# The modulation bank of the second expert layer, computed between the two expert layers instead of in the mixer

## The diff under test

Bank 5 leaves the mixer stage: its four quarters go out of `PLAN` and out of the ring of four, so that five banks are left there, and the order of the banks becomes 0, 2, 3, 1, 4. Its four 2 MB pieces are loaded into the ring of half slots as items 48 to 51, after the 48 halves of layer 0 and ahead of the slot of the pooling weights, which becomes item 52. TensorE multiplies them after the last scatter of layer 0, in the place of four matmuls of `keep_clock` and ahead of the pooling bands. VectorE adds the bias and multiplies the gain after `norm_mod`; GpSimd clears two rows of banks, loads bias and gain before the norm's power, and sends the bank's columns and row to their places afterwards.

```diff
--- before.py
+++ after.py
@@ -93,11 +93,12 @@
 U_END = {p: max(n for n, u in enumerate(UNITS) if u[0] == p) + 1 for p in range(8)}
 U_EARLY = U_END[Q_A]
 
-MODS = (0, 2, 3, 5, 1, 4)
+MODS = (0, 2, 3, 1, 4, 5)
+MODS_A = MODS[:5]
 MPOS = {b: n for n, b in enumerate(MODS)}
 
-GAIN_BANKS = (2, 3, 5, 4)
-GAIN_PIECES = {2: (0, 2), 3: (2, 4), 5: (0, 2), 4: (0, 0)}
+GAIN_BANKS = (2, 3, 4, 5)
+GAIN_PIECES = {2: (0, 2), 3: (2, 4), 4: (0, 0), 5: (0, 2)}
 
 
 SPLIT_PROJ = (I_A, G_A, F_F, F_B)
@@ -108,8 +109,8 @@
 
 _m = "m"
 PLAN = [
-    [14, _m, 15, _m, 16, 17],
-    [18, _m], [19, _m], [20], [21], [22], [23, _m], [24, _m], [25], [26, _m], [27, _m], [28, 29], [_m, _m, _m, _m],
+    [14, 15, 16, 17],
+    [18], [19], [20], [21], [22], [23, _m], [24, _m], [25], [26, _m], [27, _m], [28, 29], [_m, _m, _m, _m],
 ]
 
 
@@ -120,7 +121,7 @@
             if what == _m:
                 stage[at] = ("mod", MODS[n // 4], n % 4)
                 n += 1
-    assert n == 4 * len(MODS)
+    assert n == 4 * len(MODS_A)
 
 
 number_quarters()
@@ -159,8 +160,9 @@
 N_MOE0 = len(RING_A)
 STAGES = ("g", "u", "d")
 M_LAYER = PAIRS * 2 * len(STAGES)
-M_POOL = M_LAYER
-N_M = 2 * M_LAYER + 1
+M_MOD, M_POOL = M_LAYER, M_LAYER + 4
+M_NEXT = M_POOL + 1
+N_M = M_NEXT + M_LAYER
 SLOT_A = {item: n for n, item in enumerate(RING_A)}
 
 NLEV = len(LEVELS) + 1
@@ -169,8 +171,8 @@
 
 ROWS = ((2, 0), (5, 1), (6, 2), (7, 3), (8, 0), (11, 1))
 EARLY_ROWS = 4
-EARLY_STORES = 5
-COLUMNS = ((4, 0), (3, 1), (10, 0), (9, 1))
+EARLY_STORES = 4
+COLUMNS = ((4, 0), (3, 1), (9, 1), (10, 0))
 OUT_AT = (8, 10, 12, 14)
 N_BIAS = 8
 PROJ_BANKS = (4, 5, 6)
@@ -263,8 +265,9 @@
         in_w = [(area(kb - 48, [F], mixer_split), area(kb - 46, [F], mixer_split)) for kb in (72.25, 80.25, 108.25)]
         xnl = area(84.25, [NT, D])
         cx = area(92.25, [NT, D])
-        gain_row = area(92.25, [3, F])
+        gain_row = area(92.25, [2, F])
         gate_gain = area(24, [F])
+        late_gain = modrow[:, 4, :]
         csil = small[:, 0:256].rearrange("p (k n) -> p k n", k=KC)
         modT = area(20, [16, 2])
         A1T = area(21, [KC, 2])
@@ -365,7 +368,7 @@
             sem("pool_u"), sem("pool_ps"), sem("pool_T"), sem("pool_Ta"), sem("pool_y"), sem("pool_h"))
 
         n_sq, n_ms, n_rstd, fin_out = sem("n_sq"), sem("n_ms"), sem("n_rstd"), sem("fin_out")
-        MODROW_ZERO, GAIN_ONES, ATD_ZERO, GATE_ONES = 1, 2, 3, 4
+        MODROW_ZERO, GAIN_ONES, ATD_ZERO, GATE_ONES, LATE_ZERO = 1, 2, 3, 4, 5
         NORM_MOE, NORM_POOL, NORM_LAST = (0, 2), 1, 3
 
 
@@ -445,18 +448,23 @@
             return 32 * sum(1 for x in range(m % MRING, m + 1, MRING) if x != M_POOL)
 
         def m_what(m):
-            l, r = (0, m) if m < M_POOL else (1, m - M_POOL - 1)
+            l, r = (0, m) if m < M_LAYER else (1, m - M_NEXT)
             return l, r // 6, STAGES[r % 6 // 2], r % 2
 
         def m_item(n, stage, half):
             l, pair = divmod(n, PAIRS)
-            return l * (M_LAYER + 1) + 6 * pair + 2 * STAGES.index(stage) + half
+            return l * M_NEXT + 6 * pair + 2 * STAGES.index(stage) + half
 
         def m_used(m, part=1):
+            if M_MOD <= m < M_POOL:
+                return mod_used, 4 * len(MODS_A) + m - M_MOD + 1
             if m == M_POOL:
                 return pool_y, 4
             l, pair, stage, _ = m_what(m)
             return MAIN[stage + "_done"], 2 * (l * PAIRS + pair) + part + 1
+
+        def mod_src(b, s):
+            return w_mod[b // 3, 256 * s:256 * s + 256, 2048 * (b % 3):2048 * (b % 3) + 2048]
 
         def moe_src(l, stage, at):
             w = {"g": w_gate, "u": w_up, "d": w_down}[stage]
@@ -493,8 +501,7 @@
                 if n >= RING:
                     sp.wait_ge(*used_a(n - RING))
                 if item[0] == "mod":
-                    _, b, s = item
-                    src = w_mod[b // 3, 256 * s:256 * s + 256, 2048 * (b % 3):2048 * (b % 3) + 2048]
+                    src = mod_src(*item[1:])
                 elif item[0] == "in":
                     src = w_in[0][:, item[1] * F:(item[1] + 1) * F]
                 else:
@@ -541,12 +548,17 @@
                 for part in range(2):
                     load_moe(m, part)
             overflow_moe(0)
+            for m in range(M_MOD, M_POOL):
+                sp.wait_ge(*m_used(m - MRING))
+                src = mod_src(MODS[-1], m - M_MOD)
+                for k in range(2):
+                    sp.dma_start(as_rows(m_slot(m), 2)[:, k, :], src[k * P:(k + 1) * P, :]).then_inc(m_loaded[m % MRING], 16)
             sp.wait_ge(*m_used(M_POOL - MRING))
             sp.dma_start(m_slot(M_POOL)[:, 0:8 * T].rearrange("p (g n) -> p g n", g=8),
                          w_pool[0].rearrange("g (c p) n -> p (g c) n", p=P)).then_inc(s_wpool, 16)
             sp.dma_start(m_slot(M_POOL)[:, 8 * T:16 * T].rearrange("p (t g n) -> p t g n", t=NT, g=4),
                          bands_d.rearrange("(t p) g n -> p t g n", p=P)).then_inc(s_wpool, 16)
-            for m in range(M_POOL + 1, N_M, 2):
+            for m in range(M_NEXT, N_M, 2):
                 for part in range(2):
                     load_moe(m, part)
             overflow_moe(1)
@@ -570,7 +582,10 @@
                     pe.wait_ge(mod_rows, MPOS[b])
                 n = SLOT_A[("mod", b, s)]
                 pe.wait_ge(loaded[n % RING], landed(n))
-                w = slot(n).rearrange("p (k j n) -> p k j n", k=2, j=4)
+                mod_products(s, slot(n))
+
+            def mod_products(s, weights):
+                w = weights.rearrange("p (k j n) -> p k j n", k=2, j=4)
                 for kk in range(2):
                     k = 2 * s + kk
                     for j in range(4):
@@ -720,7 +735,7 @@
 
             pe.wait_ge(merged, NLEV)
             pe.wait_ge(qt_ready, 1)
-            pe.wait_ge(mod_rows, 5)
+            pe.wait_ge(mod_rows, 4)
             for tt in range(NT):
                 if tt:
                     pe.wait_ge(*taken(len(UNITS) - 1))
@@ -770,8 +785,8 @@
                 last.then_inc(catT_ps, 1)
 
             pe.wait_ge(*taken(len(UNITS) - 1))
-            pe.wait_ge(mod_rows, 5)
-            pe.wait_ge(gain_done, 3)
+            pe.wait_ge(mod_rows, 4)
+            pe.wait_ge(gain_done, 2)
             def project_out(n):
 
                 nh, q = divmod(n, PARTS)
@@ -1015,7 +1030,11 @@
 
 
             pe.wait_ge(MAIN["sc_add"], 4 * PAIRS)
-            keep_clock(6, 4)
+            pe.wait_ge(mod_rows, len(MODS_A))
+            for q in range(4):
+                m = M_MOD + q
+                pe.wait_ge(m_loaded[m % MRING], m_landed(m))
+                mod_products(q, m_slot(m))
             pe.wait_ge(pool_u, NT)
             pe.wait_ge(s_wpool, 32)
             bands = m_slot(M_POOL)[:, 8 * T:16 * T].rearrange("p (t g n) -> p t g n", t=NT, g=4)
@@ -1029,6 +1048,7 @@
                 last.then_inc(pool_ps, 1)
             pe.wait_ge(pool_T, 1)
             pe.wait_ge(pool_Ta, 1)
+            pe.wait_ge(mod_rows, len(MODS))
             w = m_slot(M_POOL)[:, 0:8 * T].rearrange("p (g n) -> p g n", g=8)
             for tt in range(NT):
                 for gh in range(2):
@@ -1288,11 +1308,11 @@
 
             def moe(l):
                 load_table(ACT.Sigmoid)
-                act.wait_ge(s_col, 96 + 32 * l)
+                act.wait_ge(s_col, 64 + 64 * l)
                 act.wait_ge(s_stored, 16 * EARLY_STORES)
                 route(l)
-                act.wait_ge(s_col, 128)
-                act.wait_ge(s_stored, 16 * len(ROWS))
+                act.wait_ge(s_col, 96 + 32 * l)
+                act.wait_ge(s_stored, 16 * (EARLY_STORES + 1 + l))
                 go = experts(l)
                 with act.If(go > 0):
                     with act.Fori(0, MORE) as r:
@@ -1361,9 +1381,9 @@
                 if b in GAIN_BANKS:
                     n = GAIN_BANKS.index(b)
                     dve.wait_ge(mod_rows, MPOS[b] + 1)
-                    dve.wait_ge(s_gain, 48 if n < 3 else 64)
+                    dve.wait_ge(s_gain, 32 if n < 2 else 48)
                     V.scalar_tensor_tensor(modrow[:, b, :], modrow[:, b, :], cst[:, C_GROW + n:C_GROW + n + 1],
-                                           gain_row[:, n] if n < 3 else gate_gain, ALU.add,
+                                           gain_row[:, n] if n < 2 else gate_gain, ALU.add,
                                            ALU.mult).then_inc(gain_done, 1)
 
             mod_rows_out(0)
@@ -1790,10 +1810,10 @@
                 return go
 
             def moe(l):
+                dve.wait_ge(s_col, 64 + 64 * l)
+                route(l)
                 dve.wait_ge(s_col, 96 + 32 * l)
-                route(l)
-                dve.wait_ge(s_col, 128)
-                dve.wait_ge(s_stored, 16 * len(ROWS))
+                dve.wait_ge(s_stored, 16 * (EARLY_STORES + 1 + l))
                 if l:
                     dve.wait_ge(s_row, 16 * len(ROWS))
                 if l == 0:
@@ -1827,6 +1847,14 @@
             moe(0)
```

(44 more changed lines are left out.)

## The computation

```python
def adaln(cond, w, b):
    return jnp.split(jax.nn.silu(cond) @ w + b, 6, axis=-1)     # w: 1024 x 6144

for layer in range(DEPTH):                                      # 2
    sh1, sc1, g1, sh2, sc2, g2 = adaln(cond_l, w_mod[layer], b_mod[layer])
    u_l = modulate(rms_norm(h_l, norm1_g[layer]), sh1, sc1)
    ...                                                         # layer 0: even_mixer, layer 1: pool_mixer
    h_l = h_l + g1 * y_l
    h_l = h_l + g2 * grouped_moe(modulate(rms_norm(h_l, norm2_g[layer]), sh2, sc2),
                                 w_router, b_router, w_gate[layer], w_up[layer], w_down[layer])
return rms_norm(h_l, final_g)
```

## Where the time went without the edit

| what | value |
|---|---|
| median of 3 runs | 873.37 us (871.11 to 876.05) |
| the profiled execution's own time | 872.05 us |
| its span in the trace | 870.2 us |
| TensorE busy (PE) | 775.6 us, 89% of the span |
| VectorE busy (DVE) | 334.7 us, 38% |
| ScalarE busy (ACT) | 195.6 us, 22% |
| bytes moved | 285.91 MB, mean 329 GB/s |

### One profiled run, no edit

How to read it: one execution, slowest core, us unless ns; L and a number is a source line. 1 busy time by engine, 2 the same in 40 slices (tenths; PEclk the granted TensorE clock), 3 DMA queues, 4 the chain that set the end, 5 groups by cost and what they waited for, 6 DMA issues and landing times.

```text
span 870.2 us, 9520 instructions
## 1 busy us (share of the span) xinstructions
PE 775.6 (89%) x3911; PEld 406.6 (47%) x3911; DVE 334.7 (38%) x608; ACT 195.6 (22%) x352; POOL 69.9 (8%) x101
## 2 busy tenths in 40 slices
PE   1699999999998899899999889876989999999982
PEld 0376676657656675424335342324542434334331
DVE  2252436658604756513223221224721323233213
ACT  3123224323203553202112011101410112111101
POOL 3100000000162541000000000001100000000000
PEclk9899999999998999999999999998999999999996
DMA  9967757707658857999999999999839999999991
GB/s 350 412 229 295 287 232 290 288 2 290 271 74 287 53 196 275 419 422 421 420 421 421 421 423 421 421 411 419 360 117 423 421 421 421 421 421 421 422 375 49
DMA packets 50046, 285.91 MB, mean 329 GB/s; under 512 B 5136, under 2 KB 6216, under 8 KB 19280
## 3 DMA queue, kind: packets, MB, share of 16 engines
q1 hardware_dynamic: 46720, 277.89, 78.5%
q0 software_dynamic: 3056, 6.81, 5.2%
q10 hardware_dynamic: 224, 0.57, 0.2%
HBM read 284.16 MB, written 1.07 MB: 328 GB/s over the span
## 4 chain that ended last, share of the span: by engine, by line
PE 62%; DMA 12%; SPq 10%; DVE 9%; issue 3%; ACT 2%; POOL 1%; ACTq 0%; POOLq 0%; DVEq 0%
PE bank L904 17%; PE bank L932 10%; SPq L518 10%; DMA sb_ring<-in_w_up 7%; PE bank L577 4%; PE bank L663 3%; PE bank L660 3%; PE bank L635 3%; PE bank L636 3%; PE bank L637 3%; DMA sb_mixer_arena<-in_rpb 3%; DMA sb_ring<-in_w_mod 2%; PE bank L885 2%; PE bank L886 2%; PE bank L946 2%
## 5 line engine op out<-in xcount | busy, mean ns | idle before, releaser
L904 PE MATMUL bank<-sb_ring,sb_gathered 128*64 128x512 f32 x512 | 142.3, 595 | 8.8 <-DMA sb_ring<-in_w_up 6.3
L904 PE MATMUL bank<-sb_ring_b,sb_gathered 128*64 128x512 f32 x512 | 142.2, 595 | 6.3 <-DMA sb_ring_b<-in_w_up 2.7
L904 PEld LDWEIGHTS bank<-sb_ring,sb_gathered 128*64 128x64 f32 x512 | 44.1, 137 | 80.0 <-issue 70.2
L904 PEld LDWEIGHTS bank<-sb_ring_b,sb_gathered 128*64 128x64 f32 x512 | 44.1, 137 | 76.2 <-issue 71.3
L932 PE MATMUL bank<-sb_ring,sb_moe_arena 128*64 128x512 f32 x256 | 74.2, 624 | 4.1 <-ACT sb_moe_arena L1267 4.1
L932 PE MATMUL bank<-sb_ring_b,sb_moe_arena 128*64 128x512 f32 x256 | 70.8, 595 | 2.8 <-ACT sb_moe_arena L1267 2.8
L1741 DVE TENSOR_TENSOR sb_moe_arena<-sb_moe_arena,bank 128x512 f32<-128x512 f32 x16 | 17.3, 1079 | 124.8 <-PE bank L904 124.8
L1755 DVE SCALAR_TENSOR_TENSOR sb_moe_arena<-bank,sb_moe_arena 128x512 f32<-128x512 f32 x32 | 22.6, 747 | 111.0 <-PE bank L932 111.0
L577 PE MATMUL bank<-sb_ring,sb_small 128*32 128x512 f32 x384 | 48.7, 633 | 15.1 <-DMA sb_ring<-in_w_mod 15.1
L663 PE MATMUL bank<-sb_mixer_arena,sb_ring 128*128 128x256 f32 (+1 forms) x192 | 57.1, 451 | 0.0
L1263 ACT ACTIVATE sb_moe_split<-sb_moe_arena 128x1024 fp32r<-128x1024 f32 x16 | 16.9, 1057 | 140.0 <-DVE sb_moe_arena L1755 140.0
(11 more groups left out here) (240 smaller groups left out, 1079.6 us busy)
## 6 DMA issues: line engine op xcount, KB each, us to landing
sb_ring<-in_w_mod SPq DMA_DIRECT2D x24, 2048.0 KB, 12.5
sb_ring_b<-in_w_gate SPq DMA_DIRECT2D x32, 1024.0 KB, 19.2
sb_ring_b<-in_w_up SPq DMA_DIRECT2D x32, 1024.0 KB, 20.3
sb_ring<-in_w_down SPq DMA_DIRECT2D x32, 1024.0 KB, 26.4
sb_ring<-in_w_gate SPq DMA_DIRECT2D x32, 1024.0 KB, 24.6
sb_ring_b<-in_w_down SPq DMA_DIRECT2D x32, 1024.0 KB, 24.8
sb_ring<-in_w_up SPq DMA_DIRECT2D x32, 1024.0 KB, 25.3
sb_ring<-in_w_in SPq DMA_DIRECT2D x8, 2048.0 KB, 17.6
```

What stands on the lines that cost most here:

```text
L904: last = mm(bank[64 * e:64 * e + 64, :], xT[:, k, at:at + 64], w[e][:, k * F:(k + 1) * F], start=k == 0, stop=k == KC - 1, tile_position=( ...
```

## Forecast, written ahead of the run

TensorE was taken to bound the mixer, and the full in-order weight queue layer 1, after a chain of dependent steps from the bands. Sum: 873.4 - 3.7 + 6.6 + 0.6 = 876.9 us, with 870.5 to 882 in 8 of 10 cases.

## Measured

Change in run time: +0.57%.

The kernel takes 878.48 us (873.69 to 879.8, 10 runs) with the change and 871.23 us (869.86 to 876.05, 10 runs) before. The ratio is 1.0057, 95% interval 1.0037 to 1.0077: slower by about 5 us. The profiled execution took 878.31 us, with a span of 876.4 us, 6.2 us above that of before.

A forecast was written before the change was run, and what follows sets the result against it.

The forecast's parts named there:

- slower by over 0.5%: Whole kernel: the change makes it more than 0.5% slower than before; chance 0.42.
- within 0.5%: Whole kernel: the time stays within 0.5% of before; chance 0.46.
- the delay by the queue: Between the layers: 8.4 MB go ahead of the pooling slot, which lands near 608.1, so the bands start 6.6 us later.
- the mixer's term: Mixer, limited by TensorE: two of bank 5's quarters lie on the chain of waits, giving back 2 x 1.85 = 3.7 us.
- the two that had been called free: Mixer: two quarters stand beside VectorE's scan and exponentials, where TensorE would wait anyway, so removing them gives nothing back.
- The strongest way to the other side: Mixer: all four quarters count, with VectorE's two operations, some 8.7 us against a 6.6 us delay; kernel takes 871 us.
- The clock costs 0.6 us ahead of the bands: At the bands: TensorE waits for pieces, so its low clock of 0.77 may last into the bands, adding 0.6 us.
- The 19.9 us are absorbed in the gap: Before layer 1's first gate matrix: idle DMA absorbs the 19.9 us; the queue restarts when slots free, 6.6 us later.

## Afterwards

### Why the prediction was right, and where its terms were off

**The main cause.** The kernel became about 5 us slower (ratio 1.0057, 1.0037 to 1.0077) because bank 5's 8.4 MB moved out of the mixer, where the DMA engines had room, into the stage where the one queue of weights ends last. At the 421 GB/s of that stage they are 19.9 us of transfer. The gap in which the queue stood still between the layers took up 10.3 of them (it shrank from 17.7 to 7.4 us), and the first expert loads, 3.3 us earlier, took off as much: 19.9 - 10.3 - 3.3 = 6.3 us, where the profiled span grew by 6.2. Only 1.7 of the 3.3 us arise where quarters were taken out (see the mixer below). With only a quarter of these bytes loaded and every instruction of the engines in place, the kernel took 872.05 us against 873.6 before (ratio 0.9989, 0.9967 to 1.0010).

**The sign and the size.** 876.9 us had been forecast, with 870.5 to 882 as the range; 878.48 us was measured, 7 us above the median of before in the same runs and 5 us by the ratio. The ratio lies just above the line of 0.5%, with its interval on both sides of it: slower by over 0.5% had been given 0.42, the largest chance had gone to within 0.5% (0.46). In the profiled executions the forecast increase of 3.5 us stands against 6.2. The terms for the mixer and for the clock were too kind by some 1.4 and 1.0 us, the delay by the queue was 0.6 us smaller than forecast, and 1 us more came in behind it. That the mixer's term came out no further off is in part luck: 1.6 us of the earlier start arose ahead of all that was taken out of the mixer.

**The mixer gives back two of the four quarters, 3.7 us.** This term was too large. The first expert loads came 3.3 us earlier, and layer 0's last scatter ended 2.3 us earlier, but 1.6 us were there ahead of all four removed quarters: the projection beside VectorE's scan, in front of them, began at 137.02 instead of 138.61. From there to the first expert load it took 1.7 us less than before. The two quarters on the chain of waits are gone; the two that had been called free because TensorE would wait there anyway leave it idle for 4.8 us behind the scan instead of 0.7, and what follows starts at a granted clock of 0.50, the lower level. The timeline of TensorE and of the queue after, and busy time by stretch:

```profile
137.02 13.97 PE L678 MATMUL bank<-sb_mixer_arena,sb_ring 128*128 128x256 f32 x64
155.80 3.68 PE L695 MATMUL bank<-sb_cst,sb_mixer_arena 128*128 128x128 f32 x16 [4.81 <-DVE sb_mixer_arena L1514]
159.27 8.24 PE L678 MATMUL bank<-sb_mixer_arena,sb_ring 128*128 128x512 f32 x16
...
333.89 3.31 SPq L525 DMA_DIRECT2D sb_ring_b<-in_w_gate  x4
```

```profile
155.80:159.50 3.70, 3.70 (x17) 3.70 (x18) 2.42 (x3) 2.51 (x5) 0.00 (x0) 0.50 0.51 215
```

and the same before, the wait 0.71 us long:

```profile
138.61 3.61 PE L663 MATMUL bank<-sb_mixer_arena,sb_ring 128*128 128x256 f32 x16
...
157.40 1.97 PE L680 MATMUL bank<-sb_cst,sb_mixer_arena 128*128 128x128 f32 x16 [0.71 <-DVE sb_mixer_arena L1494]
159.21 7.03 PE L663 MATMUL bank<-sb_mixer_arena,sb_ring 128*128 128x512 f32 x16
...
337.22 2.01 SPq L518 DMA_DIRECT2D sb_ring_b<-in_w_gate  x4
```

That is 1.7 + 1.2 = 2.9 us lost at the lower clock in this trace. All seven traces with this mixer (the change and its six variants) show the 4.8 us of idling and the slow transposes (3.37 to 3.68 us instead of 1.97); in four of them the projection behind stayed at 7.03. That the idling caused the low clock was not tried by itself here. The projection beside the scan began at 135.9 to 138.5 in the seven; with the same mixer that varies by 2.6 us, and of the kernel before there is one trace. Counted from there, the first expert load came 2.8 to 3.1 us earlier than before in the four traces with 7.03 us, and 1.6 to 1.8 us earlier in the three, the change among them, with 8.2 us. That is what the mixer gives back, less than the 3.7 us forecast in every trace. The strongest way to the other side, that all of a bank's four quarters count and VectorE's operations with them (8.7 us), was reached in none.

**The bands wait 6.6 us longer for the queue.** They landed at 605.0, where 608.1 less the mixer's 3.7 had been forecast, and started 3.65 us later than before, 6.0 after taking off layer 0's earlier end. This step held. Some 0.7 us of the 6.0 are not the queue's: with the bank's loads and products left out, the bands came 9.4 us after the first matmul behind layer 0, where they had come 8.75 us after it before. The wait of the bands isn't the limit itself, though: with the pooling slot loaded first the bands started at 600.67, and the kernel was as slow as with the change (876.93 us, ratio 1.0061), because then layer 1's first loads waited for the pooling slot's place, and the queue idled as long (7.4 us) in another spot. With the first loads reordered around that place the gap fell to 4.1 us and the ratio to 1.0024 (1.0006 to 1.0042, which still overlaps the change's interval), with the bands at full clock besides. By these traces what counts is how long the queue stands still, whoever makes it wait.

**The clock costs 0.6 us ahead of the bands.** It cost 1.65 (the bands took 7.24 us instead of 5.59), with 3.7 us of idling of TensorE in front of them. Three filler matmuls in that place brought them back to 5.47 us and the first gate matrices 1.2 us forward, to 645.34; the time, 875.43 us with a ratio of 1.0035 (1.0012 to 1.0057), isn't told apart from the change's. Together, -2.3 by the mixer at layer 0's end, +6.0 by the queue and +1.65 by the clock make 5.3 us, and the queue of layer 1 started again at 650.19 instead of 644.95, 5.2 us later. From there to the end it took 226.2 us, 225.3 before.

**The 19.9 us are absorbed in the gap.** About half of them were (10.3 us). The forecast said that the queue starts again when layer 1 frees its first slots, whatever has been loaded before, and that was right; but it took the gap as large enough without counting it. A gap that can take all 19.9 us would have to be larger than the 17.7 us that it was, and filling it pushed back the very event that ends it.

### What to carry to other kernels

Where one in-order queue of weights ends last, count a move of bytes as queue time: bytes over the rate of that stage, less what the gap really shrinks, less what the queue starts earlier. A change of order that frees an engine from a wait gains nothing if the queue then stands still elsewhere for a slot, so look at the bandwidth in small slices and add up what is missing. Work that fills a wait of TensorE isn't free to take away: what follows the new idle time may run at the lower clock.

### What the runs showed of the hardware that was not expected

The same 32 matmuls of the pooling bands took 5.4 to 5.6 us in some traces and 7.2 to 7.3 in others, and the granted clock went with what TensorE had done just before them. It was 1.00 (2.4 GHz throughout) behind 2.96 us of idling before the change, behind 2.82 with the reordered loads, and with no idling in the kernels with the filler and with a quarter of the bytes. It was 0.76 to 0.77 (1.2 GHz in the first part) behind 3.7 us with the change, 3.8 with the pooling slot first, and 5.7 with bank 5 left out. In that last one four filler matmuls had been issued, but they ended 5.7 us ahead of the bands, and did not keep the clock: filler counts where it stands. The Trainium skill, TensorE: Matmul & The Clock Gate, in the section What's actually happening, says that "the default state is throttled, and activity releases the throttle"; these traces agree, with 0.50 for the 3.7 us of transposes behind 4.8 us of idling.

The full queue moved 420 to 422 GB/s in every undisturbed stretch of the expert layers. The Trainium skill, DMA: Bandwidth & Descriptors, in the section Measured, has 425 GB/s for a 16 MB load issued from GpSimd with the neighbouring core idle; these traces, with loads of 1 MB in SyncE's queue, come within 1% of it. Its section Where 436 GB/s comes from says that for transfers between HBM and SBUF the HBM side, about 358 GB/s, binds, a figure that the section Measured gives for both cores streaming; by it the 8.4 MB would be an estimated 23.4 us, and the measured 421 decides for this kernel on one core.
